# Mixer and MoE trunk layer on one core: small TensorE products between the passes of w_out, modulation rows stored in another order, 32-row down products in four column groups

**Profiler page.** How to read it: one execution, slowest core, us unless ns; L and a number is a source line. 1 busy time by engine, 2 the same in 40 slices (tenths; PEclk the granted TensorE clock), 3 DMA queues, 4 the chain that set the end, 5 groups by cost and what they waited for, 6 DMA issues and landing times.

```text
span 1156.5 us, 16653 instructions
## 1 busy us (share of the span) xinstructions
PE 1029.0 (89%) x6369; PEld 392.4 (34%) x6370; DVE 399.1 (35%) x678; ACT 187.8 (16%) x308; POOL 10.3 (1%) x14
## 2 busy tenths in 40 slices
PE   5999999999899989888888889999988888888886
PEld 2877647433223222222222223333222222222222
DVE  0775475623323222222222222322322222222225
ACT  2685113400111000000000000100000000000002
POOL 0010000000000000000000000000000000000000
PEclk9999998999999989999999999999999999999999
DMA  9996586799999999999999998999999999999994
GB/s 373 390 337 246 206 319 242 296 405 421 429 428 429 427 431 429 428 429 431 428 431 429 429 430 359 402 426 430 428 430 429 430 429 430 428 431 429 431 427 198
DMA packets 43601, 456.12 MB, mean 394 GB/s; under 512 B 4598, under 2 KB 5594, under 8 KB 15898
## 3 DMA queue, kind: packets, MB, share of 16 engines
q1 hardware_dynamic: 41664, 453.13, 93.7%
q10 hardware_dynamic: 1914, 2.67, 0.7%
HBM read 454.73 MB, written 1.05 MB: 394 GB/s over the span
## 4 chain that ended last, share of the span: by engine, by line
DMA 45%; PE 44%; DVE 5%; ACT 3%; issue 2%; ACTq 0%; SPq 0%; DVEq 0%
DMA pairs<-in_w_gu 44%; PE ps L785 17%; PE ps L813 7%; PE ps L768 7%; PE ps L642 2%; PE ps L532 1%; PE ps L534 1%; PE ps L533 1%; DVE area L1494 1%; DMA ring<-in_ada_w 1%; PE ps L614 1%; DVE area L1491 1%; PE ps L479 1%; DVE area L1488 1%; PE ps L798 1%
## 5 line engine op out<-in xcount | busy, mean ns | idle before, releaser
L785 PE MATMUL ps<-pairs,area 128*32 128x512 f32 x3200 | 388.2, 621 | 70.9 <-DMA pairs<-in_w_gu 70.7
L1514 DVE TENSOR_TENSOR merged<-merged,ps 128x2048 f32<-128x2048 f32 x33 | 75.5, 2288 | 567.7 <-PE ps L768 567.7
L785 PEld LDWEIGHTS ps<-pairs,area 128*32 128x32 f32 x3200 | 93.5, 108 | 354.2 <-issue 293.5
L813 PE MATMUL ps<-pairs,areas 128*64 128x512 f32 x544 | 120.5, 595 | 4.8 <-ACT areas L1113 4.8
L1109 ACT ACTIVATE area<-area 128x512 f32<-128x512 f32 x33 | 20.8, 630 | 535.5 <-DVE area L1488 535.5
L768 PE MATMUL ps<-ye,areas 64*128 64x512 f32 x272 | 79.0, 706 | 0.7 <-ACT ye L1117 0.7
L727 PE MATMUL ps<-x_sb,area 128*64 128x512 f32 x272 | 65.9, 605 | 1.1 <-DVE area L1463 0.3
L813 PEld LDWEIGHTS ps<-pairs,areas 128*64 128x64 f32 x544 | 38.7, 137 | 74.8 <-issue 74.0
L813 PE MATMUL ps<-areas 128*64 128x512 f32 x256 | 58.5, 598 | 4.5 <-ACT areas L1113 4.5
L1117 ACT ACTIVATE ye<-ps 128x512 f32<-128x512 f32 x33 | 19.7, 597 | 239.4 <-PE ps L813 239.4
L813 PE MATMUL ps<-hv,areas 128*64 128x512 f32 x256 | 57.7, 592 | 0.0
(11 more groups left out here) (243 smaller groups left out, 805.1 us busy)
## 6 DMA issues: line engine op xcount, KB each, us to landing
pairs<-in_w_gu SPq DMA_DIRECT2D x128, 2048.0 KB, 23.3
pairs<-in_w_dn SPq DMA_DIRECT2D x32, 2048.0 KB, 29.9
areas<-in_w_dn SPq DMA_DIRECT2D x16, 2048.0 KB, 28.0
hv<-in_w_dn SPq DMA_DIRECT2D x16, 2048.0 KB, 32.3
ring<-in_ada_w SPq DMA_DIRECT2D x24, 1024.0 KB, 7.7
ring<-in_w_in SPq DMA_DIRECT2D x14, 1024.0 KB, 11.2
ring<-in_w_out SPq DMA_DIRECT2D x4, 1024.0 KB, 8.5
ring<-in_w_br_pool SPq DMA_DIRECT2D x3, 1024.0 KB, 5.0
```

What stands on the lines that cost most here:

```text
L785: last = mm(hidden(q, c), xg[:, kk % 4, rows_at:rows_at + PART], both(unit, q), start=False, stop=(kk == GU_UNITS - 1), skip_group_check=True)
L813: last = mm(ps[CAP * h:CAP * h + CAP, DOWN, :], lhs, unit[:, r * D + h * BANK:r * D + (h + 1) * BANK], start=(u == 0 and r == 0), stop=(u ...
L1514: V.tensor_tensor(yacc[:, :, :], yacc[:, :, :], ps[:, TURN:8, :].rearrange("p (t h) n -> p t (h n)", t=TT), ALU.add)\
```

**Old kernel.**

| | value |
|---|---|
| median, three runs | 1156.82 us |
| profiled execution, span | 1158.2 us, 1156.5 us |
| PE busy | 1029.0 us (89%) |
| DVE, ACT busy | 399.1 us (35%), 187.8 us (16%) |
| HBM read | 454.73 MB, 394 GB/s over the span |
| GB/s in the 40 slices, slices 2 to 9 | 337 246 206 319 242 296 405 421 |
| GB/s in the slices 10 to 23, 26 to 38 | 426 to 431 |
| GB/s in the slices 24 and 25 (694 to 752 us) | 359 402 |
| mean granted TensorE clock | 0.977 of full speed |

**Task.**

```python
mod = (silu(c) @ ada_w + ada_b)[:, None, :]
shift1, scale1, gate1, shift2, scale2, gate2 = jnp.split(mod, 6, axis=-1)
h = rmsnorm(x, pre1_g) * (1.0 + scale1) + shift1
p = h @ w_in                                   # q, k, v, pooling input, two gates
merged = g_attn * (attn @ w_br_attn) + g_pool * (pool @ w_br_pool)
x = x + gate1 * rmsnorm(merged @ w_out, post1_g)
h = rmsnorm(x, pre2_g) * (1.0 + scale2) + shift2
logits = h @ router_w + router_b               # top 4 of 32, softmax over the four
# for every expert e and the tokens routed to it:
gu = xb @ w_gu[e] + b_gu[e]                    # 1024 x 2048
act = (up + 1.0) * gate * sigmoid(1.702 * gate)
y = act @ w_dn[e] + b_dn[e]                    # 1024 x 1024
x = x + gate2 * rmsnorm(y, post2_g)
```

**Modification.** The modulation rows of the second and third group are stored with half of their rows already dealt in two, so that four products instead of eight turn each into columns. These products and the router's constant ones stand between the passes of the third and fourth unit of `w_out`. The split into high and low parts is done in another order around parts 15 to 17 and part 35. The gate/up weights of the second place are loaded in eight units of 1 MB, each waiting for its own half of a buffer. The down products of a 32-row chunk go to four groups of 32 output rows instead of two of 64: the two halves of the contraction, `r`, are summed later, by the scatter, whose selection matrix holds the rows of a small chunk twice (`slot`).

```diff
+        def gu_unit(kk):
+
+            return gu_pairs[kk // 2][:, (kk % 2) * SLOT_W:(kk % 2 + 1) * SLOT_W]
...
+        MODROWS = (1, 4, 7)
+
+        def deal(copy, rows_at, bank):
+
+            done = s["modrow_ready"]
+            copy(modrow[64 - rows_at:128 - rows_at, :], ps[64 - rows_at:128 - rows_at, bank, :]).then_inc(done, 1)
+            for u in range(2):
+                own = slice(256 * u, 256 * u + 256)
+                copy(modrow[rows_at:rows_at + 64, own].rearrange("q (i p) -> q i p", i=2),
+                     ps[rows_at:rows_at + 64, bank, own].rearrange("q (p i) -> q i p", i=2)).then_inc(done, 1)
...
+            def second_gate_up():
+
+                last = sp.value_load(base[0:1, bass.ds(1 + 2 * EXPERTS, 1)], min_val=0, max_val=MAX_CHUNKS)
+                for kk in range(GU_UNITS):
+                    src = w_gu[0, 1, 2 * (kk // 2) * P:2 * (kk // 2 + 1) * P, :].rearrange("(p i) n -> p i n", i=2)
+                    sp.wait_ge(m["gu_used"], last * GU_UNITS + (kk + 1))
+                    sp.dma_start(gu_unit(kk), src[:, kk % 2, :]).then_inc((gu_in, gu_odd)[kk % 2][kk // 2], 16)
...
+            second_gate_up()
...
-                    last.then_inc(pair_used, 1)
+                        if (t, h) == (1, 1):
+                            last.then_inc(pair_used, 1)
+                        if between is not None:
+                            between(4 * half + 2 * t + h)
...
+            def ada_col(j, i, bank):
+
+                view = ps[:, bank, 0:16].rearrange("p (q i) -> p i q", i=4)
+                return mm(view[:, i, :], modrow[:, i * P:(i + 1) * P], k("quad"), start=True, stop=True)
+
             def ada_cols(j, bank):
 
-                pe.wait_ge(s["modrow_ready"], j + 1)
-                view = ps[:, bank, 0:16].rearrange("p (q i) -> p i q", i=4)
-                dealt = {0: (), 1: (2, 4), 2: (0, 2)}[j]
+                pe.wait_ge(s["modrow_ready"], MODROWS[j])
                 for i in range(4):
-                    if dealt:
-                        a, b = dealt
-                        mm(view[:, i, a:b], in_pairs(modrow[:, 256 * (i // 2):256 * (i // 2 + 1)], i % 2),
-                           k("quad")[:, a:b], start=True, stop=True)
-                    a, b = {0: (0, 4), 1: (0, 2), 2: (2, 4)}[j]
-                    last = mm(view[:, i, a:b], modrow[:, i * P:(i + 1) * P], k("quad")[:, a:b], start=True, stop=True)
+                    last = ada_col(j, i, bank)
                 last.then_inc(s["modcol_done"], 1)
...
-            project_split("w_out", 2, 0, DB)
+
+            def router_constant(kk):
+
+                return mm(ps[:, 4, 0:EXPERTS], diag[:, kk, :], rw_sb[:, kk, :], start=(kk == 0), stop=False,
+                          skip_group_check=True)
+
+            def in_third(n):
+
+                if n == 0:
+                    pe.wait_ge(s["modrow_ready"], MODROWS[2])
+                if n < 4:
+                    last = ada_col(2, n, 7)
+                    if n == 3:
+                        last.then_inc(s["modcol_done"], 1)
+                    return
+                if n == 4:
+                    pe.wait_ge(s["spread_ready"], 1)
+                    pe.wait_ge(s["shift_ready"], 1)
+                    pe.wait_ge(router_in, 32)
+                router_constant(n - 4)
+
+            def in_fourth(n):
+
+                if n < 4:
+                    router_constant(4 + n)
+                elif n == 4:
+                    mm(ps[:, 4, 0:EXPERTS], ones[0:1, :], rb_sb[0:1, :], start=False, stop=True, skip_group_check=True)\
+                        .then_inc(s["logit0_done"], 1)
+
+            project_split("w_out", 2, 0, DB, in_third)
             pe.wait_ge(act_lo_ready, 8)
-            ada_cols(2, 7)
-            pe.wait_ge(s["spread_ready"], 1)
-
-            pe.wait_ge(s["shift_ready"], 1)
-            pe.wait_ge(router_in, 32)
-            for kk in range(DB):
-                mm(ps[:, 4, 0:EXPERTS], diag[:, kk, :], rw_sb[:, kk, :], start=(kk == 0), stop=False)
-            mm(ps[:, 4, 0:EXPERTS], ones[0:1, :], rb_sb[0:1, :], start=False, stop=True)\
-                .then_inc(s["logit0_done"], 1)
-            project_split("w_out", 3, 0, DB)
+            project_split("w_out", 3, 0, DB, in_fourth)
             spread_over(2, 6)
...
-                        lhs = actT[:, 4 * r + 2 * half + rest, :]
+                        lhs = actT[:, 4 * r + 2 * half + rest, 0:PART * parts]
                         for h in range(2):
-                            last = mm(ps[CAP * h:CAP * h + CAP, DOWN, :], lhs,
-                                      unit[:, r * D + h * BANK:r * D + (h + 1) * BANK],
-                                      start=(u == 0 and r == 0), stop=(u == DN_UNITS - 1 and r == 1))
+                            at, ws = CAP * h + (PART * r if parts == 1 else 0), slice(r * D + h * BANK, r * D + (h + 1) * BANK)
+                            last = mm(ps[at:at + PART * parts, DOWN, :], lhs, unit[:, ws],
+                                      start=(u == 0 and (r == 0 or parts == 1)),
+                                      stop=(u == DN_UNITS - 1 and (r == 1 or parts == 1)))
                     last.then_inc(m["dn_used"], 1)
...
-                split_hi(p)
+                split_hi(*((14,) if p == 14 else (15, 16)))
...
-            split_hi(16, 17)
+            split_hi(17)
...
-            A(modrow[:, :], ps[:, 6, :], ACT.Copy).then_inc(s["modrow_ready"], 1)
+            deal(nc.scalar.copy, 0, 6)
...
-                V.tensor_copy(modrow[:, :], ps[:, bank, :]).then_inc(s["modrow_ready"], 1)
+                if j == 0:
+                    V.tensor_copy(modrow[:, :], ps[:, bank, :]).then_inc(s["modrow_ready"], 1)
+                else:
+                    deal(V.tensor_copy, 64, bank)
...
-            split_lo(14, 15)
+            split_lo(14, 15, 16)
             ada(3)
+            split_lo(17)
...
-            split_lo(*range(16, 20))
+            split_lo(18, 19)
...
-            split_lo(34)
+            split_lo(34, 35)
             dve.wait_ge(s["logit0_done"], 1)
             V.tensor_copy(logit0[:, :], ps[:, 4, 0:EXPERTS]).then_inc(s["logit0_ready"], 1)
-            split_lo(35)
...
-    put("slot", np.concatenate([np.where(within < PART, PART * n + 1 + within, -1) for n in range(CHUNKS_SMALL)]
+    put("slot", np.concatenate([PART * n + 1 + within % PART for n in range(CHUNKS_SMALL)]
```

More of the change, by code:

```diff
@@ L228, in build @@
         unit_in = [sem(f"unit_in{i}") for i in range(RING)]
-        gu_in = [sem(f"gu_in{i}") for i in range(GU_PAIRS)]
+        gu_in, gu_odd = ([sem(f"{name}{i}") for i in range(GU_PAIRS)] for name in ("gu_in", "gu_odd"))
         dn_in = [[sem(f"dn_in{parity}{half}") for half in range(DN_PAIRS)] for parity in range(ROUND)]
@@ L371, in _ @@
             sp.wait_ge(s["base_ready"], 3)
-            gate_up_after(1, 1)
+            second_gate_up()
             def expert_at(n):
@@ L420, in parts_of, with project_split @@
                     yield p % 2, w_hi[:, p % PAIRS, :], w_lo[:, p % PAIRS, :]
-            def project_split(name, i, bank, n_k):
+            def project_split(name, i, bank, n_k, between=None):
                 for half, whi, wlo in parts_of(name, i):
@@ L772, in scatter, with gate_up @@
                 last.then_inc(m["scattered"], 1)
-            def gate_up(g, e, parts):
+            def gate_up(g, e, parts, by_unit):
                 for kk in range(GU_UNITS):
@@ L780, in gate_up @@
                         pe.wait_ge(gu_in[kk // 2], 16 + 16 * e)
-                    unit = gu_pairs[kk // 2][:, (kk % 2) * SLOT_W:(kk % 2 + 1) * SLOT_W]
+                    elif by_unit:
+                        pe.wait_ge(gu_odd[kk // 2], 16)
+                    unit = gu_unit(kk)
                     for c in range(parts):
@@ L799, in turn_act, with down @@
                 last.then_inc(m["turned"], 1)
-            def down(g, e, parity):
+            def down(g, e, parity, parts):
                 pe.wait_ge(m["actT_ready"], g + 1)
@@ L810, in down, with chunk @@
                     for r in range(2):
-                        lhs = actT[:, 4 * r + 2 * half + rest, :]
+                        lhs = actT[:, 4 * r + 2 * half + rest, 0:PART * parts]
                         for h in range(2):
-                            last = mm(ps[CAP * h:CAP * h + CAP, DOWN, :], lhs,
-                                      unit[:, r * D + h * BANK:r * D + (h + 1) * BANK],
-                                      start=(u == 0 and r == 0), stop=(u == DN_UNITS - 1 and r == 1))
+                            at, ws = CAP * h + (PART * r if parts == 1 else 0), slice(r * D + h * BANK, r * D + (h + 1) * BANK)
+                            last = mm(ps[at:at + PART * parts, DOWN, :], lhs, unit[:, ws],
+                                      start=(u == 0 and (r == 0 or parts == 1)),
+                                      stop=(u == DN_UNITS - 1 and (r == 1 or parts == 1)))
                     last.then_inc(m["dn_used"], 1)
```

(12 more changed lines are left out.)

**Effect.** The edit saved 0.84% of the run time.

The changed kernel takes 1148.83 us (median of 6 runs, 1147.81 to 1149.76), the kernel before 1156.87 us (6 runs, 1154.58 to 1160.29). The ratio is 0.9916, with a 95% interval of 0.9889 to 0.9942. The profiled executions have spans of 1156.5 us before and 1148.0 us after.

The account below looks back on a forecast made before the run. It took the experts' weight loads as the bound, so only an earlier start, the dip and what follows the last weights pay: 3.5 + 3.4 + 1, about 8 us, giving 1149.0 us, range 1145.0 to 1153.0.

Parts of the forecast that it names:

- What bounds it: Experts from place 2 on: they run at the DMA's pace, 426 to 431 GB/s in all slices but two.
- The feared way to a slower kernel: PE, waiting inside w_out and less busy per expert, loses its clock there and at the tail: 1160 us; slower got 0.03.
- The start: Mixer ahead of the expert loads: the stream of weights starts earlier, 3.5 us saved.
- Splitting parts 15 to 17 in another order: At 81 to 84 us PE waited for a low part; about 1 us from this or four products dropped earlier.
- The four products fewer per modulation row: Small products at w_out: four modulation products fewer save 0.9 us; those dropped in the earlier group share about 1 us.
- Spreading the small products between the passes of w_out: Fourth w_out unit takes 7.96 us, the third 5.89 us, as under a lower clock; spreading gives back 2.1 us.
- a loss that had been put at up to 1 us: VectorE's diagonal and router factors come later, next to the first y quarters, costing up to 1 us.
- The us won at the start pass on whole to the end: The down load at 249.45 us waits for PE's first chunk, so the 3.5 us pass on whole.
- Loading the second place's gate/up weights in 1 MB units gives nothing: Second place: that load starts some 2 us earlier, but the down load still waits for PE's first chunk; no gain.
- The dip at 694 to 752 us: Small experts' down saving is hidden behind the DMA, but for perhaps 1 us in the dip's second half.
- The end: Last 32-row expert, weights there: four groups cut its down from 7.11 us to 3.7 us, 3.4 us saved.

Follow-up runs that it names:

- the mixer's part alone: Kernel before with the new split order, modulation rows and small products between w_out passes, experts left as before; 1153.56 us against 1158.48 us, ratio 0.9956.

**Why the prediction came out right, and which of its steps did not.**

**Main cause.** The experts' weights stream at 426 to 432 GB/s, and that stream now begins 7.0 us earlier (first gate/up product at 217.24 us instead of 224.26 us; 6.0 to 7.5 us if each profile with the new mixer is held against each with the old), while the last down, the only one whose length reaches the end, is 2.95 us shorter to its scatter (7.78 to 4.83 us). With the mixer's part alone the ratio is 0.9956 (0.994 to 0.9972), with the down groups alone 0.9972 (0.9957 to 0.9988); their product is 0.9928, inside the interval of the whole change (0.9889 to 0.9942).

**What bounds it: right.** The forecast was that only an earlier start of the expert loads, the dip of their rate at 694 to 752 us and what follows the last weights can pay. PE lost 45.6 us of busy time and the span 8.5 us. The spared time turned into waits for weights: idle time of PE for gate/up loads rose from 70.7 us to 102.1 us. The feared way to a slower kernel, a PE that is less busy and so loses its clock, came in its first half only: the mean granted clock is 0.969 instead of 0.977, and 0.968 with the down groups alone against 0.983 with the mixer's part alone, but the time that this costs lies where PE waits for weights anyway.

**The start: right in kind, undersized.** 3.5 us were forecast and 7.0 us came. By terms:

- Splitting parts 15 to 17 in another order was put, with another term, at about 1 us. By itself it takes the second stick-breaking products from 96.58 us to 93.09 us, with a wait of 2.34 us cut to 0.50 us and the granted clock up from 0.87 to 1.00 between 84 and 96 us. This is the term that was mis-sized, 3.5 us instead of 1 us or less: no slow passes behind the wait were counted. Alone it gives a ratio of 0.9947 (0.9926 to 0.9968). The timing can't tell that from the 0.9956 of the whole mixer's part; the traces can, with a first gate/up product at 219.36 us and 216.81 us.
- The four products fewer per modulation row were to give 0.9 us for one of the two rows. Each gives that. For one row, from the pool products to those of the branch the chain of waits has 11.46 us before (131.17 to 142.63) and 10.53 us after (128.06 to 138.59). For the other, its products take 1.74 us before (193.45 to 195.19) and, put back in a block of four, 0.80 us (188.67 to 189.47).
- Spreading the small products between the passes of w_out was to give back 2.1 us by keeping the clock up. The profiled pair seems to show even more: 18.54 us down to 14.73 us for the two w_out units. But the attribution was wrong. The low clock of the kernel before (0.72 from 192 to 204 us) is absent there in three other profiles with the same block of small products: from spreading product to spreading product they take 16.84 to 16.85 us, the kernel before 19.96 us, the changed kernel in a second profile 16.14 us. With the small products of the changed kernel put back in a block, four per row, the clock did fall there, and still the first gate/up product starts at 217.03 us, against 217.04 us with them spread on the same chip (ratios 0.99 and 0.9923). Counted from the second stick-breaking products, spreading is worth 0.5 us (124.30 to 123.77 us): it saves 1.4 us inside w_out where the clock falls and loses 0.8 us to VectorE behind it (3.49 us instead of 2.70 us to the next transposes), a loss that had been put at up to 1 us.

So the 7.0 us of the profiled pair are 3.1 us ahead of the second stick-breaking products (96.58 to 93.47), 2.5 us by the rest of the mixer's edits (126.3 us down to 123.8 us from there to the first gate/up product), and 1.4 us that the kernel before happened to lose to its low clock in the profile taken (127.7 us instead of 126.3 us).

**The us won at the start pass on whole to the end: nearly.** The lead passes the load-bound stream: 4.90 us at the first down load and 4.84 us at the last pair of gate/up weights with the split order alone. In the changed kernel 7.04 us became 5.80 us. The loss falls at the dip. PE's wait for the third pair of an expert's gate/up weights, one ahead of the dip and one behind it, before and after:

```profile
679.61 2.02 PE L785 MATMUL ps<-pairs,area 128*32 128x512 f32 x16 [1.18 <-DMA pairs<-in_w_gu]
...
861.52 2.01 PE L785 MATMUL ps<-pairs,area 128*32 128x512 f32 x16 [1.12 <-DMA pairs<-in_w_gu]
```

```profile
671.80 2.03 PE L831 MATMUL ps<-pairs,area 128*32 128x512 f32 x16 [0.87 <-DMA pairs<-in_w_gu]
...
855.73 2.04 PE L831 MATMUL ps<-pairs,area 128*32 128x512 f32 x16 [1.18 <-DMA pairs<-in_w_gu]
```

The lead is 7.81 us ahead of the dip and 5.79 us behind it, and stays 5.80 us to the last pair. Its change there doesn't follow the edit: a second profile of the changed kernel goes from 6.50 to 5.10 us, the one with the small products in a block from 7.52 to 7.95 us, and the one with nothing but the 1 MB units from 2.01 to 0.24 us. Why it changes stays open. What is lost is not in the bytes but in the landing of the last of them. The rate of the loads from 1124 to 1140 us in 40 slices of 0.4 us, before and after, and after also the busy share of the 16 DMA engines in tenths:

```profile
GB/s 410 410 410 492 369 451 492 369 410 532 369 369 451 492 369 369 492 451 369 492 451 369 492 410 369 533 410 369 492 410 410 492 410 410 451 328 82 0 0 0
```

```profile
DMA  8979969969979989310000000000002000000000
GB/s 369 573 328 410 574 287 451 573 287 410 573 328 410 532 369 410 164 82 0 41 41 0 41 0 0 0 0 0 0 0 41 0 0 0 20 0 0 0 0 0
```

Counted from 0, the rate falls in slice 35 before (from 1138.0 us) and is 0 from slice 37 on. After, it falls in slice 16 (from 1130.4 us), 7.6 us earlier, but single packets trail until slice 22 (1132.8 us). The last down half landed at 1133.97 us (issued at 1101.80 us, 32.17 us to the landing), before at 1139.7 us (1107.42 and 32.3 us), which is a lead of 5.8 us: some 2 us of the 7.6 us went into that thin tail. The two small figures in slices 30 and 34 come behind the last packets of slice 22. From 1131.20 to 1133.20 us the mean busy share of the 16 DMA engines is 0.06 at 25 GB/s, as much as one engine of 16 makes, so one late engine fits the rows; what makes it late was not tried. The Trainium skill, "DMA: Bandwidth & Descriptors", section "Two DMAs through the same engine are not ordered", says that nothing orders DMAs across the 16 engines; the trailing packets fit that.

**Loading the second place's gate/up weights in 1 MB units gives nothing: right by the trace, not settled by the times.** Alone the units leave the first down load 25.18 us behind the first product (before 25.19 us), yet their ratio is 0.9969 (0.9952 to 0.9986).

**The dip at 694 to 752 us was to pay 1 us: missed.** PE gets through the 32-row expert's down there in 3.5 us less, and then waits. Timeline of PE after the change, the large expert behind it:

```profile
739.37 3.79 PE L831 MATMUL ps<-pairs,area 128*32 128x512 f32 x32
743.32 3.81 PE L831 MATMUL ps<-pairs,area 128*32 128x512 f32 x32 [0.15 <-DMA pairs<-in_w_gu]
748.29 2.03 PE L831 MATMUL ps<-pairs,area 128*32 128x512 f32 x16 [1.16 <-DMA pairs<-in_w_gu]
```

Before, that expert's gate/up began at 750.50 us and ran without a wait. Now it begins 11.1 us earlier and ends up waiting for weights. The dip itself is a wait of SyncE for gate/up buffers that PE still reads, while it works on the two chunks of 64 rows ahead of the small expert: the longest one takes 33.8 us before and 36.8 us after. The rate in the two slices of the dip is the same (359 and 402 GB/s before, 353 and 407 after).

**The end: right, a little oversized.** The last down was to save 3.4 us with its weights there, and its products run in half the time, as forecast from gate/up (16 in 1.92 us, 0.12 us each). 2.95 us came. Of the 0.45 us that lack, 0.27 us is a wait for the weights of its second half, which had not quite landed; with the down groups alone this wait is 0.98 us. From the last pair to the scatter the saving is 2.67 us (19.77 to 17.10 us).

So the forecast of 1149.0 us, from 3.5 us at the start, 3.4 us at the end and 1 us at the dip, met the measured 1148.83 us although each of the three sizes was off. The start was 3.5 us too small, the dip 1 us too large, the end 0.7 us too large, and the lead lost 1.2 us on the way, which was not forecast. The rows add up: 7.04 - 1.24 + 2.67 = 8.47 us, with 8.5 us in the span. The mechanism was right; that the sum came within 0.2 us of the time is luck.

**What to carry to other kernels.**

Where weight loads bound the long part, look for the moment from which the loads run without a break, and count every us that the serial part before it loses; then count what stands behind the last load. TensorE time between the two was free here: 45.6 us less of it gave 8.5 us, all of it from the two ends. When a profile shows a stretch of low clock, profile the unchanged kernel more than once before you price its removal: the stretch may be elsewhere in the next run.

**What the runs showed of the hardware.**

- The low clock moves between runs and neighbours. It stood at 24 to 36 us (mean 0.86), 84 to 96 us (0.87) and 192 to 204 us (0.72) in the kernel before. With the mixer unchanged and only the down groups or only the 1 MB units changed, it stood at 84 to 96 us (0.86 in both) and at 138 to 150 us (0.86 in both), and was 1.00 at 192 to 204 us. With the split order alone it stood at 137 to 143 us (0.72). In the first profile of the changed kernel it stood nowhere between 20 and 224 us, and in its second at 198 to 210 us (0.86) and 216 to 222 us (0.72), where the first five units of gate/up took 10.78 us instead of 9.22 us. The Trainium skill, "TensorE: Matmul & The Clock Gate", section "What's actually happening", calls the number of slow matmuls at a kernel's start run-variable; in these two profiles of one kernel the slow stretches behind the start vary as well.
- The clock also fell where PE was recorded as busy throughout: with the small products in a block (3.0 us of them, 188.67 to 191.69 us) PE was busy 6.00 us of 6.00 from 186 to 192 us and again from 192 to 198 us, where the mean granted clock was 0.72.
- A load at full rate can end with packets that trail, and the wait ends with the last of them. In the changed kernel the full rate ended at 1130.4 us, the last packets came until 1133.2 us, and the load landed at 1133.97 us.
